# Stick-breaking attention with its keys along the free axis, on one Trainium2 core

## The diff under test

The scores are laid with queries on partitions and keys along the free axis. Six matmuls of an identity in bf16 add -1e30 to hidden keys; samples read their past through a query tile with every second sample zeroed, 32 columns at a time. ScalarE takes sigmoid(-z) and sigmoid(z) of both heads. VectorE multiplies sigmoid(-z) up from the last key backwards (`scan`, five segments a head) and multiplies the other sigmoid with it (`weigh`). TensorE turns the weights, 12 blocks a head (`turn_w`), ScalarE copies them to SBUF, and `values` follows as before. `keep_sums` and GpSimd's masks are gone. For the last pair, w_o is fetched in halves of its columns, and the last modulation slice into the place of the normed input, all three from the end of the last pair's projections; the next-to-last slice is used a pair earlier. GpSimd now makes the rests of the first half of w_o, and four instead of nine slices of w_o are multiplied before `values` of the last pair.

```diff
-    sb("sums_end", [P, P], c=phase_a)
     k_tok = sb("k_tok", [P, NT, P], c=phase_a)
     v_tok = sb("v_tok", [P, NT, P], c=phase_a)
-    ntri_at = next_place()
...
+    hidden = sb("hidden", [P, 4, P], BF16, c=phase_a)
+    ident_b = sb("ident_b", [P, P], BF16, c=phase_a)
+    q_eo = sb("q_eo", [P, 2, P], c=phase_a)
...
+    def backwards(buf, first, n):
+        return bass.AP(tensor=buf, offset=first + n - 1, ap=[[ZC, P], [-1, n]])
+    Q_ROWS = (896, 0, 512, 1024)
+    PAST_ROWS = 256
+    SEGMENTS = ((1024, 512), (512, 384), (896, P), (0, 256), (256, 256))
+    K_ROWS = (0, 512, 1024, 896)
+    SELF_T, PAST_T = 1280, 1408
+    TURNS = tuple((K_ROWS[kb] + P * (qt - kb), Q_ROWS[qt] + P * kb) for kb in range(NTP) for qt in range(kb, NTP)) \
+        + ((SELF_T, PAST_ROWS + P), (PAST_T, PAST_ROWS))
...
-        def serve_pair(p, more, w_o_too=False):
+        def serve_pair(p, more, last_loads=False):
             sp.dma_start(slots_in_z[:, bass.ds(p * 2 * ZIN, 2 * ZIN), :], zero_rows(ZIN)).then_inc(zeros_stored, 16)
             sp.dma_start(slots_out_z[:, bass.ds(p * 2 * ZOUT + 2, 2 * ZOUT), :], zero_rows(ZOUT)).then_inc(zeros_stored, 16)
             store_pair(p)
             if more:
                 load_pair(p + 2, False)
+            if last_loads:
+                sp.wait_ge(fill_ready, (NPAIR - 1) * FILLS + 4)
+                sp.dma_start(w_o[:, :, 0:D // 2], wo_v[:, :, 0:D // 2]).then_inc(wo_loaded[0], 16)
+                sp.dma_start(ada_w11[:, :, :], ada_v[:, :, 11 * ADW:12 * ADW]).then_inc(ada11_loaded, 16)
+                sp.dma_start(w_o[:, :, D // 2:D], wo_v[:, :, D // 2:D]).then_inc(wo_loaded[1], 16)
             sp.wait_ge(o_ready, p + 1)
             sp.dma_start(past_v[:, :, :], cv_v[:, :, bass.ds((p + 1) * P, P)]).then_inc(past_v_loaded, 16)
-            if w_o_too:
...
+            if not last_loads:
+                sp.wait_ge(ada_mm, p + 5)
+                sp.dma_start(ada_w[:, 0], ada_v[:, :, bass.ds((p + 5) * ADW, ADW)]).then_inc(ada_loaded[0], 16)
         with sp.Fori(0, NPAIR - 2) as p:
             serve_pair(p, True)
-        serve_pair(NPAIR - 2, False, w_o_too=True)
-        sp.dma_start(w_o[:, NPAIR // 2:NPAIR], wo_v[:, NPAIR // 2:NPAIR]).then_inc(wo_loaded, 16)
+        serve_pair(NPAIR - 2, False, last_loads=True)
...
+        pool.affine_select(out=hidden[:, 0:2, :], in_=hidden[:, 0:2, :], compare_op=ALU.is_gt, fill=HIDDEN, base=0,
+                           pattern=[[0, 2], [-1, P]], channel_multiplier=1).then_inc(consts_set, 1)
...
+        pool.affine_select(out=hidden[:, 3, :], in_=hidden[:, 3, :], compare_op=ALU.is_gt, fill=HIDDEN, base=0,
+                           pattern=[[-1, P]], channel_multiplier=1).then_inc(hidden_set, 1)
+        pool.wait_ge(hidden_set, 1)
+        own = hidden[:, 3, :].rearrange("p (s j) -> p s j", s=NS)
+        pool.affine_select(out=own, in_=own, compare_op=ALU.is_ge, fill=HIDDEN, base=SS - 1,
+                           pattern=[[SS, NS], [0, SS]], channel_multiplier=-1).then_inc(hidden_set, 1)
+        for k in range(NPAIR):
+            rest_of_wo(pool, 0, k)
...
+        act.preload_act_table(ACT.Sigmoid)
         def attend(p, split, last=False):
-            halves = (slice(0, ZH), slice(ZH, ZC))
+            heads = (slice(0, ZH), slice(ZH, ZC))
+            def round_o(ks):
+                for k in ks:
+                    act.activation(o_hi[:, k, :], o_T[:, k, :], ACT.Copy).then_inc(o_hi_ready, 1)
+            def round_wo(ks):
+                for k in ks:
+                    act.activation(wo_hi[:, k, :], w_o[:, k, 0:D // 2], ACT.Copy).then_inc(wo_hi_ready, 1)
             if last:
                 act.wait_ge(fill_ready, NPAIR * FILLS)
                 act.wait_ge(o_kept, NPAIR - 1)
-                for k in range(NPAIR - 2):
...
+                round_o(range(2))
+                act.wait_ge(wo_loaded[0], 16)
+                act.wait_ge(ada_mm, 3 + NPAIR)
+                round_wo(range(2))
+            act.wait_ge(z_ready, p + 1)
+            for a in heads:
+                act.activation(ew_a[:, a], z[:, a], ACT.Sigmoid, scale=-1.0).then_inc(left_ready, 1)
+            for a in heads:
+                act.activation(ew_t[:, a], z[:, a], ACT.Sigmoid).then_inc(take_ready, 1)
             if last:
-                act.wait_ge(wo_loaded, 32)
...
+                round_o(range(2, NPAIR - 2))
+                round_wo(range(2, NPAIR - 2))
+            for h, a in enumerate(heads):
+                act.wait_ge(wT_mm, 2 * p + h + 1)
+                act.activation(ew_w[:, a], z[:, a], ACT.Copy).then_inc(wT_kept, 1)
             if last:
-                for k in (NPAIR - 2, NPAIR - 1):
-                    act.activation(wo_hi[:, k, :], w_o[:, k, 0:D // 2], ACT.Copy).then_inc(wo_hi_ready, 1)
+                round_wo((NPAIR - 2, NPAIR - 1))
...
                 dve.tensor_scalar(q_T[:, SEQ:TOK], src[:, 0:P], SCALE, None, ALU.mult)
+                for e in range(2):
+                    cols = src[:, 0:P].rearrange("p (g e i) -> p g e i", e=2, i=SS)[:, :, e, :]
+                    dst = q_eo[:, e, :].rearrange("p (g e i) -> p g e i", e=2, i=SS)[:, :, e, :]
+                    dve.tensor_scalar(dst, cols, SCALE, None, ALU.mult)
                 ins = dve.tensor_copy(k_T[:, SEQ:TOK], src[:, P:2 * P])
...
-        def attend(p, more, split, slice_too=True):
-            halves = (slice(0, ZH), slice(ZH, ZC))
+        def attend(p, more, split):
+            def scan(h):
+                dve.wait_ge(left_ready, 2 * p + h + 1)
+                for first, n in SEGMENTS:
+                    first += h * ZH
+                    ins = dve.tensor_tensor_scan(backwards(ew_a, first, n), backwards(ew_a, first, n), zeros[:, 0:n], 1.0,
+                                                 ALU.mult, ALU.add)
+                ins.then_inc(scanned, 1)
+            def weigh(h):
+                a, b = h * ZH, h * ZH + ZH - 1
+                dve.wait_ge(take_ready, 2 * p + h + 1)
+                dve.wait_ge(scanned, 2 * p + h + 1)
+                dve.tensor_tensor(ew_t[:, a:b], ew_t[:, a:b], ew_a[:, a + 1:b + 1], ALU.mult).then_inc(w_ready, 1)
             if not more:
-                for k in range(3):
+                for k in range(2):
                     rest_of_o(k)
-            for i, a in enumerate(halves):
...
+            scan(0)
+            scan(1)
             if more:
                 keep(p + 1, 0)
-            else:
...
+            weigh(0)
             if more:
                 keep(p + 1, 1)
-
...
+            weigh(1)
             if more:
-                dve.wait_ge(logw_ready, p + 1)
                 for f in (2, 3, 4, 5, 8):
                     keep(p + 1, f)
-            if not more:
+                dve.wait_ge(kv_stored, 64 * (p + 1))
+                dve.wait_ge(o_ready, p + 1)
+                for f in (6, 7):
+                    keep(p + 1, f)
+                keep_slice(p, zb(3))
+            else:
                 keep_slice(p, fill_ps[:, 1, :])
-                for k in range(NPAIR):
-                    rest_of_wo(dve, 0, k)
+                for k in range(2, NPAIR - 2):
+                    rest_of_o(k)
...
-        def scores(p, slices):
+        def scores(p):
             pe.wait_ge(fill_kept, p * FILLS + 7)
             pe.wait_ge(o_kept, p + 1)
-            def score(h, bank, a, k, queries, start):
+            def score(h, at, queries, keys, start=False):
                 d = slice(HD * h, HD * h + HD)
-                n = queries.stop - queries.start
-                return acc(zb(bank + h, a, a + n), k[d], q_T[d, queries], start=start)
+                at += h * ZH
+                return acc(z[:, at:at + keys.stop - keys.start], q_T[d, queries], k_T[d, keys], start=start)
             for h in range(2):
-                score(h, 0, 0, k_T[:, 0:P], slice(0, SEQ), True)
+                score(h, Q_ROWS[3], slice(3 * P, SEQ), slice(0, SEQ), True)
             for h in range(2):
-                score(h, 2, 0, k_T[:, P:2 * P], slice(P, SEQ), True)
+                score(h, Q_ROWS[2], slice(2 * P, 3 * P), slice(0, 3 * P), True)
             for h in range(2):
-                mm = score(h, 2, 384, k_T[:, 3 * P:4 * P], slice(3 * P, SEQ), False)
+                score(h, Q_ROWS[0], slice(0, P), slice(0, P))
+            pe.wait_ge(ada_kept, p + 4)
+            for h in range(2):
+                score(h, Q_ROWS[1], slice(P, 2 * P), slice(0, 2 * P), True)
+            for h in range(2):
+                score(h, PAST_ROWS + P, slice(SEQ, TOK), slice(SEQ, TOK))
+            for e in range(2):
+                for g in range(NG4):
+                    for h in range(2):
+                        d, at, own = slice(HD * h, HD * h + HD), h * ZH + PAST_ROWS, slice(CW * g, CW * g + CW)
+                        acc(z[own, at:at + P], q_eo[d, e, own], past_kT[d, 2 * g + e, :])
+            pe.wait_ge(ident_b_ready, 1)
+            pe.wait_ge(hidden_set, 2)
+            for h in range(2):
```

(195 more changed lines are left out.)

12 lines of the change are left out of this document (removed).

## What the kernel has to compute

```python
def _stick_breaking_attend(q, k, v, q_pos, k_pos):
    z = jnp.einsum('bqhd,bkhd->bhqk', q, k).astype(jnp.float32) * (SB_HEAD_DIM ** -0.5)
    visible = (k_pos[None, :] < q_pos[:, None])[None, None]
    log_beta = jax.nn.log_sigmoid(z)
    log_keep = jnp.where(visible, jax.nn.log_sigmoid(-z), 0.0)
    suffix = lax.cumsum(log_keep, axis=3, reverse=True)
    suffix = jnp.concatenate([suffix[..., 1:], jnp.zeros_like(suffix[..., :1])], axis=-1)
    weights = jnp.where(visible, jnp.exp(log_beta + suffix), 0.0)
    return jnp.einsum('bhqk,bkhd->bqhd', weights.astype(v.dtype), v)
```

## Where the time went without the edit

| | us |
|---|---|
| median of 3 executions | 829.73 (828.91 to 831.3) |
| the profiled execution, its own time | 829.43 |
| its span in the profile | 827.6 |
| TensorE matmuls busy | 772.8 (93%) |
| VectorE busy | 576.3 (70%) |
| ScalarE busy | 479.7 (58%) |
| GpSimd busy | 95.1 (11%) |
| share of the chain that ended last: PE / DMA / DVE | 83% / 5% / 5% |

### Profiler output for the unedited kernel

The page is one execution under the profiler, slowest core; times in us unless marked ns, Lnnn a source line. Parts: engine busy times, 40 slices in busy tenths (PEclk is TensorE's granted clock), DMA queues, the critical chain, the costliest instruction groups (busy, mean ns, idle before and its releaser), DMA issues.

```text
span 827.6 us, 13552 instructions
## 1 busy us (share of the span) xinstructions
PE 772.8 (93%) x4196; PEld 584.8 (71%) x4197; DVE 576.3 (70%) x720; ACT 479.7 (58%) x540; POOL 95.1 (11%) x165
## 2 busy tenths in 40 slices
PE   2799999999999999599989799999999999999987
PEld 0477778778787878368874577777777778777642
DVE  1375565747465555775677787888888878888697
ACT  5333553646464645671454677777777777777513
POOL 3000202111111202120002720000000000000040
PEclk9989999999999999889998999999999999999999
DMA  8937193939577593720029888857999999998563
GB/s 313 347 131 241 45 333 125 362 101 316 152 259 219 193 287 125 277 105 13 1 79 404 330 355 355 326 203 320 369 400 389 394 389 395 394 405 325 202 223 135
DMA packets 94971, 213.85 MB, mean 258 GB/s; under 512 B 4634, under 2 KB 55898, under 8 KB 88803
## 3 DMA queue, kind: packets, MB, share of 16 engines
q1 hardware_dynamic: 89620, 194.16, 64.3%
q0 software_dynamic: 2880, 10.49, 3.5%
q10 hardware_dynamic: 2448, 8.91, 2.7%
HBM read 181.56 MB, written 44.56 MB: 273 GB/s over the span
## 4 chain that ended last, share of the span: by engine, by line
PE 83%; DMA 5%; DVE 5%; ACT 2%; SPq 2%; issue 2%; POOL 1%; ACTq 0%; POOLq 0%; DVEq 0%
PE z L1184 38%; PE fill_ps L1921 18%; PE z L1921 11%; PE z L1148 5%; DMA ada_w<-in_ada_w 4%; PE z L1282 2%; PE fill_ps L1839 1%; PE z L1833 1%; PE fill_ps L1148 1%; SPq L1450 1%; PE fill_ps L1184 1%; POOL slots_in L572 1%; PE fill_ps L1315 1%; PE fill_ps L1833 1%; DMA w_pair<-in_sb_w_qkv 1%
## 5 line engine op out<-in xcount | busy, mean ns | idle before, releaser
L539 DVE TENSOR_TENSOR w_lo<-exp_w,w_hi 128x1024 fp32r<-128x1024 f32 x192 | 223.6, 1223 | 50.4 <-ACT w_hi L535 50.1
L535 ACT ACTIVATE w_hi<-exp_w 128x1024 fp32r (+1 forms) x192 | 196.1, 1055 | 57.2 <-PE z L1184 39.1
L1184 PE MATMUL z<-w_hi,x_slotT_hi 128*128 128x512 f32 x288 | 122.0, 424 | 2.9 <-ACT x_slotT_hi L761 1.3
L1184 PE MATMUL z<-w_lo,x_slotT_hi 128*128 128x512 f32 x288 | 113.4, 394 | 0.0
L1184 PE MATMUL z<-w_hi,x_slotT_lo 128*128 128x512 f32 x288 | 90.7, 396 | 0.1
L1921 PE MATMUL fill_ps<-h_hi,wp_hi 128*128 128x512 f32 x192 | 77.9, 406 | 1.5 <-DVE h_lo L1684 1.4
L1921 PE MATMUL fill_ps<-h_lo,wp_hi 128*128 128x512 f32 x192 | 76.9, 400 | 0.0
L1921 PE MATMUL fill_ps<-h_hi,wp_lo 128*128 128x512 f32 x192 | 76.3, 398 | 0.0
L1184 PEld LDWEIGHTS z<-w_hi,x_slotT_hi 128*128 128x128 f32 x288 | 54.2, 188 | 19.7 <-issue 5.5
L1184 PEld LDWEIGHTS z<-w_lo,x_slotT_hi 128*128 128x128 f32 x288 | 54.2, 188 | 15.0 <-issue 3.8
L1184 PEld LDWEIGHTS z<-w_hi,x_slotT_lo 128*128 128x128 f32 x288 | 53.9, 188 | 13.4 <-DVE x_slotT_lo L976 0.5
(11 more groups left out here) (352 smaller groups left out, 1483.1 us busy)
## 6 DMA issues: line engine op xcount, KB each, us to landing
exp_w<-in_exp_w_gate SPq DMA_DIRECT2D x18, 2048.0 KB
exp_w<-in_exp_w_up SPq DMA_DIRECT2D x18, 2048.0 KB
exp_w<-in_exp_w_down SPq DMA_DIRECT2D x17, 2048.0 KB
ada_w<-in_ada_w SPq DMA_DIRECT2D x12, 2048.0 KB, 10.6
slots_in<-zeros SPq DMA_DIRECT2D x7, 2048.0 KB, 13.2
w_pair<-in_sb_w_qkv SPq DMA_DIRECT2D x24, 512.0 KB, 5.7
slots_out<-y_slot ACTq DMA_DIRECT2D x17, 512.0 KB, 10.1
x_slot<-slots_in SPq DMA_DIRECT2D x16, 512.0 KB, 9.4
```

The source lines that it names most:

```text
L535: act.activation(w_hi[:, u % RING, :].unsqueeze(1), raw_unit(b, u), ACT.Copy).then_inc(hi_ready, 1)
L539: dve.tensor_tensor(w_lo[:, u % RING, :].unsqueeze(1), raw_unit(b, u), w_hi[:, u % RING, :].bitcast(F32).unsqueeze(1), ALU.subtract).then_ ...
L1184: return pe.matmul(out, lhsT, rhs, start=start, stop=stop, skip_group_check=True)
```

## Expected

TensorE was taken to bound the attention loop. About -8 us over seven pairs, some -1 us at the first pair's wait and -6 us in the last pair sum to -15 us: 815 us, 804 to 825 in 8 of 10 cases.

## On the chip

New time over old: 0.9755, so faster.

| | before | after |
|---|---|---|
| median, us | 829.32 (828.29 to 831.3) | 810.23 (807.81 to 811.48) |
| ratio, 95% interval | | 0.9755 (0.9734 to 0.9776) |
| the profiled execution's own time, us | 829.43 | 809.8 |
| span in the profile, us | 827.6 | 808.0 |
| granted TensorE clock, mean | 0.981 | 0.977 |

The change made the kernel 19.1 us faster: 815 was forecast, with a range of 804 to 825. First the page after: engine, busy us, share of the span, instructions.

What follows compares the result with a forecast made beforehand.

Steps and rivals of the forecast that it cites:

- Suffix sums out, turns in: On TensorE in each pair: suffix sums of 4.59 us go, 24 transposes of 128 columns add 3.1 us.
- The scores: On TensorE in each pair: columns kept, sixteen wider past scores at their old price, six mask matmuls add 0.7 us.
- Seven pairs and the first wait: Attention loop: net -0.8 to -1.3 us a pair, about -8 us over seven, some -1 us where the first pair waits.
- VectorE fits under the projections: VectorE in each pair: scans end about 9 us after the scores, second weighting near 14, before 16.8 us.
- the way to slower that the forecast named: Third projection waits some 4.5 us a pair for VectorE's copy behind 7 us scans: 858 us; slower had chance 0.11.
- The last pair: Loses the 9.96 us slice wait, gains a bare chain; with 3.5 us of output matmuls returned, -6 us.
- The forecast's path, from sigmoid to the values: Last pair: sigmoid, two scans, two products, turn, copy, some 15 us, then values of about 3.4 us, ending near 361.
- The sum: Whole kernel: seven pairs, first wait and last pair together give -15 us, so 815 us.

## Review

### Why the prediction was right in direction and range, and too small

The main cause of the 19.1 us: TensorE, which bounds the attention loop, has some 2.5 us less to do in each pair of heads. A steady pair lasts 35.24 us instead of 37.72: the suffix sums' place is taken by turns that cost 1.97 us less, and the scores take 0.56 us less. That it is TensorE's time and not the lighter work of the other engines was shown by doing the 24 turns of the weights twice: every steady pair grew by just the 2.62 us that the turns take, and the kernel by 15.3 us (18.7 in the profiled executions).

- *Suffix sums out, turns in.* The forecast set 4.59 us against 3.1 for 24 transposes. Right in kind, a little small: the turns take 2.62 us, so this gives 1.97 us a pair, not 1.5.
- *The scores.* This is the term that was mis-sized: the forecast left the sixteen past scores "at their old price" without a reason and added 0.7 us for masks. The masks cost 0.53 us. But the past scores fell from 1.79 to 0.60 us, with weights of 32 columns, written into four column groups, instead of 128. With sixteen matmuls of the old width added, these took 1.78 us beside the 0.60 of the narrow ones on the same moved data, and the kernel took 12.2 us more. So the scores got 0.56 us shorter, by the starts of instructions (4.27 to 3.71 us), where 0.7 us more was forecast: 1.26 us a pair, some 9 us over seven.
- *Seven pairs and the first wait.* Forecast 8 and 1 us, measured 18.4 together by the start of the last pair. The forecast's own terms (4.59 - 3.1 - 0.7) make 0.8 us a pair, or 5.5 us over seven; nothing in it bears out the 1.3 that it names as the upper end. With the turns 0.5 us and the scores 1.26 us better, 0.8 becomes the 2.5 us measured, 17.4 us over seven pairs; the first wait is the rest, about 1 us as forecast. From the fourth steady pair on the kernel before took 37.9 us instead of 37.72, for which no run gives a reason.
- *VectorE fits under the projections.* Right. Scans were put at up to 3.5 us a half and took 7.00 us for both; the second product, forecast near 14 us behind the scores, ends 13.8 us behind them (146.37 to 160.16) and 3 us before the turns start. The room is small, though: with every scan done twice the third projection waited 5.3 us a pair for a copy queued behind them, then ran at a granted clock of 0.77, and the kernel took 869.7 us. So the way to slower that the forecast named was real, at 858 us, and 12 us too cheap: it left out about 16 us that the lower clock takes after the waits.
- *The last pair.* Forecast 6 us of gain, measured 3.6 (45.57 us before, 41.93 after). The gain hangs on the early fetch: with the last three fetches issued when the pair's transposes end, 10.51 us of DMA came into the chain and the pair took 6.2 us more. The forecast's path, from sigmoid to the values, came out right: they end 26.0 us after the pair's first work, where 25.6 was forecast. What was missed is a second path beside it, VectorE's subtractions for the modulation rows, slowed by GpSimd. GpSimd makes the rests of w_o now, and while it does, four subtractions of VectorE take 6.69 us, and TensorE waits 1.6 us for the rows behind them. With the rests of w_o made by VectorE again the same subtraction took 0.82 us, and the last pair 40.23 us: a gain of 5.3 us over the kernel before, near the 6 forecast.
- *The sum.* Forecast 15 us, measured 19.1 by the medians. In the two profiled executions the lead is 22.0 us at the output projection and 19.6 at the end; the 2.4 us between come and go in executions whose code there is the same. Of the 22.0 us, 18.4 were made before the last pair and 3.6 in it. That the total lies in the range owes something to luck: the pairs gave twice what was forecast, the last pair little more than half.

### What to carry to other kernels

Where one engine's queue is busy without a gap, count its instructions by what they cost in their own form: width of weights, column groups and row halves, not only how many there are and how many columns they move. Work taken off it pays in full, and work added beside it costs nothing as long as the queue in front of the next copy that it needs stays short enough; look for that copy, not for the last result. When work is handed to an idle engine, look at what its neighbours are doing at that moment.

### What the runs showed of the hardware that was not expected

- Sixteen float32 matmuls of 64 rows and 128 moved columns: 1.78 us with 128 columns of weights, 0.60 us with 32 columns in four column groups. With 128 columns of weights and 16 moved columns they took 1.79 us, as long as with 128 moved.
- VectorE's subtraction over 640 columns with two operands in SBUF: 0.82 us alone, about 1.7 us while GpSimd does subtractions of its own on SBUF; GpSimd's took 1.27 to 4.36 us each. "SBUF — State Buffer" in the Trainium skill, on the engine side's ports, says that the two share a port pair which one of them holds for a whole instruction; the trace agrees in that each lengthened the other's subtractions (GpSimd's two alone took 2.52 us), and does not show which held the pair when.
- The backward scan: 2.28 ns a column, against 1.14 for a product.
- With every scan done twice, TensorE's granted clock after a wait of 5.0 us was 0.77 over the next 7.41 us: the matmuls came at a pitch of 0.43 us first (179.10 to 179.53, the level of 1.2 GHz) and of 0.23 us in the later part (2.4 GHz).
